# Long convolution: three low-part subtractions on GpSimd, five taps on TensorE instead of eight

**Trace summary.** The page is one execution under the profiler, slowest core; times in us unless marked ns, Lnnn a source line. Parts: engine busy times, 40 slices in busy tenths (PEclk is TensorE's granted clock), DMA queues, the critical chain, the costliest instruction groups (busy, mean ns, idle before and its releaser), DMA issues. The chain is left out here.

```text
span 1486.5 us, 25655 instructions
## 1 busy us (share of the span) xinstructions
PE 1471.3 (99%) x9545; PEld 1279.4 (86%) x9545; DVE 1005.7 (68%) x1304; ACT 853.0 (57%) x1316; POOL 507.2 (34%) x207
## 2 busy tenths in 40 slices
PE   9999999999999999999999999999999999999998
PEld 8888889888888888888988888888888887888886
DVE  6776567567777567765665776557765589877654
ACT  6555576445555565555675655555555678655544
POOL 2434400001444335444341444434344300144442
PEclk9999999999999999999999999999999999999999
DMA  7655542235565645555533565545655453265552
GB/s 260 226 206 197 184 142 86 89 115 184 198 199 186 208 157 186 207 191 192 184 115 114 187 206 190 193 156 191 209 195 186 170 202 110 100 213 186 206 184 87
DMA packets 48812, 259.99 MB, mean 175 GB/s; under 512 B 5584, under 2 KB 5968, under 8 KB 28144
## 3 DMA queue, kind: packets, MB, share of 16 engines
q1 hardware_dynamic: 29520, 190.49, 36.5%
q10 hardware_dynamic: 19152, 68.53, 14.0%
q0 software_dynamic: 80, 0.14, 0.0%
HBM read 258.08 MB, written 1.05 MB: 174 GB/s over the span
## 5 line engine op out<-in xcount | busy, mean ns | idle before, releaser
L379 POOL TENSOR_TENSOR dn_lo<-raw_dn,dn_hi 128x1024 fp32r<-128x1024 f32 x138 | 471.8, 3419 | 833.7 <-ACT dn_hi L362 824.8
L366 DVE TENSOR_TENSOR gu_lo<-raw_gu,gu_hi 128x2048 fp32r<-128x2048 f32 x161 | 369.4, 2294 | 182.7 <-ACT gu_hi L352 181.4
L612 PE MATMUL banks<-h_both,gu_hi 128*128 128x512 f32 x2016 | 478.2, 390 | 0.0
L612 PEld LDWEIGHTS banks<-h_both,gu_hi 128*128 128x128 f32 x2016 | 378.1, 188 | 78.4 <-ACT gu_hi L352 0.2
L352 ACT CAST gu_hi<-raw_gu 128x2048 fp32r<-128x2048 f32 x160 | 305.0, 1906 | 12.1 <-PE banks L386 12.0
L619 PEld LDWEIGHTS banks<-h_both,gu_lo 128*128 128x128 f32 x2016 | 258.5, 191 | 9.8
L619 PE MATMUL banks<-h_both,gu_lo 128*128 128x256 f32 x2016 | 261.6, 283 | 0.0
L386 PE MATMUL banks<-dn_hi,act_hi 128*128 128x512 f32 x528 | 207.2, 393 | 0.0
L386 PE MATMUL banks<-dn_lo,act_hi 128*128 128x512 f32 x528 | 207.2, 392 | 0.0
L386 PE MATMUL banks<-dn_hi,act_lo 128*128 128x512 f32 x528 | 205.6, 389 | 0.0
L559 DVE TENSOR_TENSOR silu<-silu,arena 128x256 f32<-128x256 f32 x126 | 179.1, 1421 | 4.3
(11 more groups left out here) (392 smaller groups left out, 1565.7 us busy)
## 6 DMA issues: line engine op xcount, KB each, us to landing
raw_gu<-units_gu SPq DMA_DIRECT2D x161, 1024.0 KB, 4.8
raw_dn<-units_dn ACTq DMA_DIRECT2D x130, 512.0 KB, 3.5
raw_dn<-units_dn SPq DMA_DIRECT2D x32, 512.0 KB, 3.5
x<-x_in SPq DMA_DIRECT2D x2, 512.0 KB, 4.7
cst<-constants SPq DMA_DIRECT2D x1, 688.0 KB, 6.0
raw_gu<-units_gu SPq DMA_DIRECT2D x2, 256.0 KB, 6.1
raw_gu<-units_gu SPq DMA_DIRECT2D x1, 512.0 KB, 7.0
lora<-low_rank SPq DMA_DIRECT2D x1, 512.0 KB, 7.2
```

Of the source, the lines that this page charges most:

```text
L366: nc.vector.tensor_tensor(gu_lo[:, p, :], raw_gu[:, p, :], gu_hi[:, p, :].bitcast(F32), ALU.subtract).then_inc(gu_lo_ready, 1)
L379: nc.gpsimd.tensor_tensor(dn_lo[:, p, 0:n], raw_dn[:, p, 0:n], dn_hi[:, p, 0:n].bitcast(F32), ALU.subtract).then_inc(dn_lo_ready, 1)
L612: ins = nc.tensor.matmul(banks[:, 2 * p + side, :], gu_hi[:, p, w], h_both[:, k, :, :].rearrange("p i t -> p (i t)"), start=k == 0, stop=F ...
```

**Old kernel.**

- median of 3 runs: 1487.98 us (1487.74 to 1488.11)
- profiled execution, its own time: 1488.31 us
- span of the profile: 1486.5 us
- PE (TensorE matmul) busy: 1471.3 us, 99%
- DVE (VectorE) busy: 1005.7 us, 68%
- ACT (ScalarE) busy: 853.0 us, 57%
- POOL (GpSimd) busy: 507.2 us, 34%
- taps on VectorE (L2687): 104 in 1201.6 to 1274.2 us, median 477 ns
- GpSimd's idle time before its first sum of squares (L2503): 87.4 us

**Reference program.**

```python
def conv_module(a, g, conv_w, conv_b, ln_g, ln_b):
    u = a * jax.nn.sigmoid(g)
    u_pad = jnp.pad(u, ((0, 0), (CONV_WIDTH_2 - 1, 0), (0, 0)))      # CONV_WIDTH_2 = 31
    y = lax.conv_general_dilated(
        u_pad, conv_w[:, None, :].astype(u.dtype), window_strides=(1,), padding="VALID",
        dimension_numbers=("NWC", "WIO", "NWC"), feature_group_count=D_CONV)   # D_CONV = 512
    y = y + conv_b.astype(y.dtype)
    y = layer_norm(y, ln_g, ln_b)
    return jax.nn.silu(y)

def second_block(...):                  # after first_block, two layers of other mixers
    x = x + 0.5 * swiglu_ffn(rms_norm(x, ffn1_norm[l]), ffn1_w13[l], ffn1_w2[l])
    h = rms_norm(x, mix_norm[l])
    proj = h @ w_in[l]
    a, g, q, k, v, fl = jnp.split(proj, splits, axis=-1)
    y_conv = conv_module(a, g, conv_w[l], conv_b[l], conv_ln_g[l], conv_ln_b[l])
    y_attn = forgetting_attention(q, k, v, fl + forget_b[l])         # 8 heads of 64
    y = jnp.concatenate([rms_norm(y_conv, out_norm_conv[l]),
                         rms_norm(y_attn, out_norm_attn[l])], axis=-1)
    x = x + y @ w_out[l]
    x = x + 0.5 * swiglu_ffn(rms_norm(x, ffn2_norm[l]), ffn2_w13[l], ffn2_w2[l])
    return rms_norm(x, final_norm)
```

**Patch.** GpSimd makes the low parts of the gu and dn pieces of unit 7 and of the gu piece of unit 8, in place of VectorE. TensorE takes the last 5 taps of the second half instead of 8, so that VectorE has 26 of its 31, and ScalarE builds 10 diagonal matrices instead of 16; VectorE's three more taps are in the last run of taps, after the second pair of attention outputs. Two waits are added so that low parts keep their order in the count.

```diff
--- before.py
+++ after.py
@@ -371,6 +371,13 @@
             count(dve, dn_lo_ready, 2 * pair + p)
             nc.vector.tensor_tensor(dn_lo[:, p, 0:n], raw_dn[:, p, 0:n], dn_hi[:, p, 0:n].bitcast(F32),
                                     ALU.subtract).then_inc(dn_lo_ready, 1)
+
+        def lo_gu_pool(pool, pair, p):
+
+            pool.wait_ge(gu_hi_ready, 2 * pair + p + 1)
+            count(pool, gu_lo_ready, 2 * pair + p)
+            nc.gpsimd.tensor_tensor(gu_lo[:, p, :], raw_gu[:, p, :], gu_hi[:, p, :].bitcast(F32),
+                                    ALU.subtract).then_inc(gu_lo_ready, 1)
 
         def lo_dn_pool(pool, pair, p, n=DN):
 
@@ -2435,7 +2442,7 @@
             FST[name] = mla_stats[:, at:at + n]
             at += n
         mean_var = FST["mv"].rearrange("p (t c) -> p t c", t=2)
-        PE_TAPS = 8
+        PE_TAPS = 5
         OWN_TAPS = LONG_TAPS - PE_TAPS
         TAP_SPLIT = ((3, 5, 8, 11, 14, 16, 21, 22, 25, 26, LONG_TAPS), (2, 3, 10, 12, OWN_TAPS))
         tap_diag = arena[:, 19:21, :].rearrange("p a b -> p (a b)")[:, 0:2 * PE_TAPS * P].rearrange("p (n c) -> p n c", c=P)
@@ -2506,6 +2513,9 @@
                 FX["pool"].done(nc.gpsimd.tensor_tensor(squares[:, 0, :], squares[:, 0, :], squares[:, 1, :], ALU.add),
                                 "sum_" + name)
 
+            lo_gu_pool(pool, *unit(s, 7))
+            lo_dn_pool(pool, *unit(s, 7))
+            lo_gu_pool(pool, *unit(s, 8))
             wait(pool, FX, "dve", ("tap", OWN_TAPS - 1, 3))
             sum_of_blocks("attn", sq_o)
             sum_of_blocks("conv", sq_z)
@@ -2764,15 +2774,12 @@
             shifts(1, 0)
             taps(1, B[0], B[1])
             shifts(1, 1)
-            lo_gu(dve, *unit(s, 7))
             reciprocals(1, 0)
             reciprocals(1, 1)
-            lo_dn(dve, *unit(s, 7))
             taps(1, B[1], B[2])
             outputs(0)
             taps(1, B[2], B[3])
             outputs(1)
-            lo_gu(dve, *unit(s, 8))
             taps(1, B[3], B[4])
             for t in range(2):
                 wait(dve, FX, "pe", ("accT", t))
@@ -2786,7 +2793,9 @@
                         ALU.subtract, ALU.mult), ("yn", t))
             wait(dve, FX, "pe", "ss_attn")
             done(nc.vector.tensor_copy(FST["rs_attn"], banks[:, 7, 0:2]), "ss_attn")
+            count(dve, dn_lo_ready, 2 * unit(s, 8)[0] + unit(s, 8)[1])
             lo_dn(dve, *unit(s, 8))
+            count(dve, gu_lo_ready, 2 * unit(s, 9)[0] + unit(s, 9)[1])
             lo_gu(dve, *unit(s, 9))
             for j in range(4):
                 wait(dve, FX, "act", ("hi_conv", j))
```

**Forecast.** VectorE and TensorE were taken as nearly level in this stage; about 5.5 us at the attention and up to 4.8 at the final taps made about 10, or 7 to 8. Taking 8.7 gave 1496.7 us, range 1490.5 to 1500.5.

**Effect.** Change in run time: +0.67%.

The changed kernel took 1496.73 us (median of 4 runs, 1496.11 to 1500.45), the kernel before 1487.86 us beside it: a ratio of 1.0067, 95% interval 1.0054 to 1.0079. It is about 8.9 us slower by the medians, which alone give 1.0060; one of the four runs took 1500.45 us, which lifts the ratio above that. The profiled execution took 1496.57 us, with a span of 1494.7 us against 1486.5.

What follows compares the result with a forecast made beforehand.

Steps and rivals of the forecast that it cites:

- The savings that fall into waits: In the mixer's stage, VectorE's about 5.7 us and TensorE's 2.8 us saved bring almost no gain; the taps end at 1274.1.
- The softmax held up by some 5.5 us: Before the second softmax, GpSimd's pieces delay VectorE by 4.8 plus 1.2 us, half the latter hidden; TensorE waits 5.5 more.
- The third piece: At the final taps, GpSimd's subtraction stops them for up to 4.8 us more, about 10 us in all.
- the second of the two forms: At the final taps, closely spaced taps hold GpSimd off and its sums come late instead; 7 to 8 us in all.

**Why the prediction was right, and where its steps were not.**

The forecast was 1496.7 us, with a chance of 0.84 for slower; the kernel took 1496.73 us against 1487.86 before, a ratio of 1.0067 (1.0054 to 1.0079).

**The main cause.** GpSimd's two subtractions for unit 7 stand across VectorE's way to the second softmax. VectorE's two `tensor_scalar` instructions of the first tap of the second half took 7.09 us instead of 0.73 and ended 0.16 us after GpSimd's second subtraction (1252.07 us). The maxima of the second softmax and ScalarE's exponentials follow from there. Behind the first of these exponentials stands, in ScalarE's order, the copy of the first softmax's turned probabilities out of PSUM, and for that copy TensorE, which in the kernel before waited 0.7 us in the whole stage, stood still for 4.8 us. With these two pieces alone given back to VectorE the kernel took 1490.07 us against 1487.16 for the kernel before beside it, ratio 1.0019: a loss of 2.9 us instead of 8.9, so about 6 us are theirs.

**Why the two engines hold each other up.** With all three subtractions replaced by fills with zeros, which read nothing, in the same place and with the same waits, it took 1488.63 us, ratio 1.0007 (0.9997 to 1.0016): the cost lies neither in the order nor in the waits. A fill is also shorter than a subtraction, so the time by itself would not show what the engines share; the trace shows more: the third fill ran its 1.81 us in the middle of the 28 taps, where the subtraction had stood for 10.7 us until they ended. For taps this fits that both engines read SBUF, though a fill differs from a subtraction in its operation too. For the `tensor_scalar`, through which most of the loss went, it is not the whole reason: it has one SBUF tensor for input, and a fill held it as well, 1.12 us instead of 0.41.

The Trainium skill says, in "SBUF — State Buffer", section "Who interferes with whom", that a VectorE instruction with two SBUF inputs contends with a GpSimd instruction that reads SBUF and not with one that only writes it. These traces agree: the subtraction issued within the last 28 taps took 15.15 us, the fill in its place 1.81 us.

**The savings that fall into waits: right.** The forecast said that the work taken off both engines would buy almost nothing. TensorE's two runs of tap passes went from 3.74 us each to 2.40 us, and TensorE then waited 2.5 us for VectorE's 28 taps, which took the predicted 11.2 us.

**The softmax held up by some 5.5 us: the size was about right, a part of the mechanism was not.** The forecast had GpSimd's first piece go in between two taps and hold the next tap for 4.8 us, an estimate of the piece's length; from the end of the taps it took 4.4 us. No tap was held anywhere: of 110, the longest took 484 ns. Taps that follow one another closely kept GpSimd out instead; the first piece, issued at 1243.62 us, ended 4.44 us after the run's end at 1245.22. What it then held was the `tensor_scalar`, which took 4.68 us instead of 0.41, an instruction with one SBUF tensor for input, which the forecast had not counted among those that can be held. The forecast also let the maxima, read from PSUM, cover half of the dn piece; the second `tensor_scalar` came first and was held for all of it. The forecast also had TensorE wait for the attention values; it waited earlier, for ScalarE's copy of the first softmax's turned probabilities, 4.8 us, and then ran at the lower clock for 2.9 us. The attention products began at 1262.95 us instead of 1257.58, 5.4 us later, or 6.2 us later if both are counted from the start of the ten taps, where the changed kernel's execution was 0.8 us ahead.

**The third piece: the second of the two forms.** The forecast left open whether the last taps would be held by 4.8 us, or would hold GpSimd off so that its sums come late. The second happened: the piece ended 4.42 us after the 28 taps, and TensorE waited 1.35 us for the sums behind it. For this form the forecast had 7 to 8 us in all, and for the other 10; it took 8.7, between the two. That this meets the measured 8.9 us so closely is luck. The form that came about was priced one to two microseconds too low: the delay of the attention products was 6.2 us, where the forecast had 5.5, and with unit 7's two pieces back on VectorE 2.9 us of loss were left, where the forecast had 1.5 to 2.5 for the rest.

**What the forecast left out: the clock.** After the waits of 4.8 and 2.5 us TensorE's granted clock was 0.51 for 2.9 us, the lower of its two levels of 1.2 and 2.4 GHz, and 0.63 over 4.5 us, of which the first 3.2 us were at 0.50. The row of the output projection after the convolution took 4.5 us instead of 3.0. That row's loss was covered here, since TensorE still waited 1.35 us for GpSimd's sums behind it. With the split of the taps alone it stood in the open: TensorE waited 5.2 us for the taps, then ran at 0.66 for 5.5 us, and the kernel took 1491.67 us, 1.5 us more than the sum of the durations had given.

**The parts.** The split of the taps alone cost a ratio of 1.0033 (1491.67 us), GpSimd's pieces alone 1.0048 (1494.38 us), both together 1.0067: less than the sum. One reason shows in TensorE's wait for the taps, 5.2 us with the split alone and 2.5 us with the whole change, in which the third subtraction no longer stands on VectorE ahead of the longer run of taps. That waits of one part also cover those of the other was not tested by itself. Fewer taps on TensorE were worth nothing, since TensorE then waited for VectorE's taps.

**What to carry to other kernels.**

Idle time on GpSimd is not free time where VectorE is on the critical path: before moving an elementwise operation there, list which VectorE instructions will run beside it and where their inputs lie, and price the move as the two engines taking turns, with whoever is first in a gap holding the other for a whole instruction. Beside a subtraction on GpSimd, VectorE's taps with two SBUF inputs held it off for the whole run of taps, the `tensor_scalar` with one SBUF tensor was held by it, and two kinds of instruction that read PSUM lost no time. Look also at what stands behind the held instruction in the order of the other engines: here TensorE's longest wait was for a copy that needed nothing of the late work; whether another order would have helped was not run. Where two engines finish level, work taken from one of them buys a wait, and a wait of some microseconds can cost TensorE its clock as well.

**What the runs showed of the hardware that was not expected.**

- A run of taps is not broken up by a waiting GpSimd instruction. In five cases in three kernels the subtraction of 128 x 2048 ended 4.41 to 4.46 us after the end of the run beside which it had been issued, though it had been there for 1.6 to 10.7 us of it.
- A `tensor_scalar` over 128 x 256 fp32 from SBUF to SBUF, 409 ns alone, took 4.68 us beside a subtraction on GpSimd, and a pair of them 0.73 us longer beside a fill that reads nothing, while taps beside such fills lost no time. Each held one ended 0.14 to 0.16 us after GpSimd's instruction (five cases in three kernels). The Trainium skill, in the same section of "SBUF — State Buffer", counts `tensor_scalar` among the operations that can run in VectorE's 2-port modes and can then contend with GpSimd; that fits, though no run here shows in which mode it ran.
- The clock after a wait was not the same each time: after waits of 2.6 us for the taps it was 0.74 over the next 6.5 us with the two pieces of unit 7 back on VectorE, and 1.00 throughout with the fills.
- Two kinds of VectorE instruction that read PSUM kept their pace beside a GpSimd subtraction of 128 x 2048 fp32. Within its last 4.4 us, the statistics of the layer norm took 1.30 us for two and the `tensor_scalar` that normalizes took 1.53 us for two, from PSUM to SBUF, both as in the kernel before, where GpSimd was idle beside the latter.
